# Attention products regrouped within a block, and the order of w_down against gate and up pieces

**Profiler page.** How to read it: one execution, slowest core, us unless ns; L and a number is a source line. 1 busy time by engine, 2 the same in 40 slices (tenths; PEclk the granted TensorE clock), 3 DMA queues, 4 the chain that set the end, 5 groups by cost and what they waited for, 6 DMA issues and landing times.

```text
span 3271.6 us, 52254 instructions; the slowest of 8 cores (3260.9 to 3271.6 us)
## 1 busy us (share of the span) xinstructions
PE 2951.8 (90%) x19733; PEld 1497.7 (46%) x20096; DVE 1454.8 (44%) x2227; ACT 1253.2 (38%) x1516; POOL 96.1 (3%) x188
## 2 busy tenths in 40 slices
PE   2167999999999998999999999969989999999996
PEld 0023355555555554555555555544434444444442
DVE  2145355555656547534343434367323333333327
ACT  0235555555555555555555555534200000000002
POOL 0000000000000000000000000000000000000000
PEclk7679999999999999999999999979999999999998
DMA  9943547677686745232323233344763444444425
GB/s 176 182 92 46 116 94 165 117 155 126 150 131 149 107 88 120 57 64 62 64 60 67 60 65 62 70 92 149 154 111 55 77 76 75 76 76 76 75 61 195
DMA packets 86082, 326.39 MB, mean 100 GB/s; under 512 B 24656, under 2 KB 43344, under 8 KB 58192
## 3 DMA queue, kind: packets, MB, share of 16 engines
q0 software_dynamic: 24768, 220.47, 37.7%
q1 hardware_dynamic: 59344, 89.98, 9.8%
q10 hardware_dynamic: 1728, 12.58, 1.9%
HBM read 449.03 MB, written 21.00 MB: 144 GB/s over the span
## 4 chain that ended last, share of the span: by engine, by line
PE 82%; DMA 6%; DVE 4%; issue 3%; another core or an unknown queue 2%; ACT 2%; SPq 1%; POOL 0%; DVEq 0%; ACTq 0%; POOLq 0%
PE ps L661 14%; PE ps L627 13%; PE ps L630 13%; PE ps L750 9%; PE ps L646 9%; PE ps L765 9%; PE ps L742 9%; PE ps L714 3%; DMA r_scr<-r 2%; PE ps L601 1%; DMA tab_scr<-tabstb 1%; DMA gub<-w_gate_up 1%; PE ps L588 1%; DMA rba<-r_scr 1%
## 5 line engine op out<-in xcount | busy, mean ns | idle before, releaser
L923 ACT ACTIVATE Eb<-ps 128x1024 bf16<-128x1024 f32 x512 | 495.6, 1020 | 390.0 <-PE ps L661 371.2
L923 ACT ACTIVATE Ea<-ps 128x1024 bf16<-128x1024 f32 x512 | 495.8, 1021 | 382.8 <-PE ps L661 361.9
L1183 DVE TENSOR_TENSOR oacc<-ps,oacc 128x774 f32<-128x774 f32 x240 | 231.0, 962 | 243.7 <-PE ps L661 243.2
L627 PE MATMUL ps<-xTb,wk 128*128 128x512 bf16 x961 | 233.1, 385 | 8.8 <-DVE rt L1157 3.7
L630 PE MATMUL ps<-wv,xTa 128*128 128x512 bf16 x962 | 228.3, 380 | 9.1 <-DVE Vpa L1168 2.5
L630 PE MATMUL ps<-wv,xTb 128*128 128x512 bf16 x960 | 228.8, 380 | 3.9 <-DVE rt L1160 0.6
L627 PE MATMUL ps<-xTa,wk 128*128 128x512 bf16 x963 | 228.4, 380 | 3.2
L966 ACT ACTIVATE sgta<-ps 128x512 f32<-128x512 f32 x44 | 26.3, 597 | 517.7 <-PE ps L742 517.7
L1334 DVE TENSOR_TENSOR acc<-ps,acc 128x512 f32<-128x512 f32 x288 | 196.9, 690 | 52.4 <-DVE acc L1334 36.3
L646 PE MATMUL ps<-qT,Kcb 64*128 64x512 bf16 x512 | 176.6, 385 | 28.0 <-ACT Eb L923 7.1
L646 PE MATMUL ps<-qT,Kca 64*128 64x512 bf16 x512 | 174.8, 383 | 22.6 <-ACT Ea L923 3.7
(11 more groups left out here) (235 smaller groups left out, 3536.9 us busy)
## 6 DMA issues: line engine op xcount, KB each, us to landing
gub<-w_gate_up POOLq DMA_DIRECT2D x44, 1024.0 KB, 10.4
xTb<-xT POOLq DMA_DIRECT2D x16, 2048.0 KB, 26.8
xTa<-xT POOLq DMA_DIRECT2D x15, 2048.0 KB, 16.5
xtoka<-x_all POOLq DMA_DIRECT2D x26, 1024.0 KB, 7.0
xtokb<-x_all POOLq DMA_DIRECT2D x26, 1024.0 KB, 7.1
wda<-w_down POOLq DMA_DIRECT2D x12, 1024.0 KB, 16.6
wdb<-w_down POOLq DMA_DIRECT2D x10, 1024.0 KB, 20.3
gm<-w_gmlp POOLq DMA_DIRECT2D x4, 2048.0 KB, 29.3
```

The costliest lines, as they stand in the source:

```text
L627: ins = e.matmul(ps[:, bank, :], wk[:, u // 2, k, (u % 2) * 128:(u % 2 + 1) * 128], X[:, k, :], start=k == 0, stop=k == KC - 1)
L923: e.activation(Eb[s // 2 % 2][:, 2 * (s % 2) + i, :], ps[:, 2 * i:2 * i + 2, :].rearrange("p a b -> p (a b)"), AF.Exp, scale=0.125).then_i ...
L1183: e.tensor_tensor(o2, p2, o2, ALU.add)
```

**Starting point.**

| what | us |
|---|---|
| median of 3 runs | 3276.79 |
| lowest and highest run | 3268.57, 3294.72 |
| the profiled execution's own time | 3273.47 |
| its span on the slowest core (core 6) | 3271.6 |
| spans of the 8 cores | 3260.9 to 3271.6 |
| TensorE busy on that core | 2951.8 (90%) |
| VectorE, ScalarE busy | 1454.8 (44%), 1253.2 (38%) |

**Task.**

```python
def one_block(q_blk):
    s = jnp.einsum('bhiqd,bhikd->bhiqk', q_blk, k,
                   preferred_element_type=jnp.float32) * scale
    p = jax.nn.softmax(s, axis=-1)
    w = p[:, :, 0] - lam * p[:, :, 1]
    return jnp.einsum('bhqk,bhkd->bhqd', w.astype(v.dtype), v)
...
f = (jax.nn.silu(h @ w_gate[l]) * (h @ w_up[l])) @ w_down[l]
x = x + _rmsnorm(f, post_ffn_g[l])
```

**Patch.**

`values` is no longer cut: all 32 products stand in the first slot. `kv_half` becomes `kv_part`: 11 of a unit's 16 products stand in the second slot, the last 5 in the next first slot. The semaphore `av_mm` counts blocks instead of half blocks, and the waits on it follow. The wait for the scaled second w_v now asks for three of its four parts ahead of the 11 products. On POOL's queue w_down group 0 is asked for after pieces 5 and 6, and group 1 after piece 11, where both stood ahead of piece 5.

```diff
-        e.wait_ge(d_hb, NT)
-        for b in range(2):
-            e.wait_ge(x1_out[b], 64)
-        load_down(0)
-        e.wait_ge(x1_ready, NT)
-        load_down(1)
         for p in range(NGU, 4 * NG):
             e.wait_ge(u_mm if (p - NGU) % 2 else g_mm, last_use(p - NGU))
             load_piece(p)
+            if p == 6:
+                e.wait_ge(d_hb, NT)
+                for b in range(2):
+                    e.wait_ge(x1_out[b], 64)
+                load_down(0)
+            if p == 11:
+                e.wait_ge(x1_ready, NT)
+                load_down(1)
...
-        def kv_half(j, u, half):
+        def kv_part(j, u, half):
...
-                e.wait_ge(wv_scaled, 4 * (j // NCH) + 2 * half + 2)
-            for k in range(8 * half, 8 * half + 8):
+                e.wait_ge(wv_scaled, 4 * (j // NCH) + half + 3)
+            for k in range(11 * half, 16 if half else 11):
...
-        def values(n, part):
+        def values(n):
...
-            for m in range(4 * part, 4 * part + 4):
+            for m in range(8):
...
             if e2 == 0:
-                if s >= 1 and (b >= 1 or j >= 1) and (j < LAST or b == 0):
-                    kv_half(j + 1 if b else j, (b - 1) % 8, 1)
+                if (b >= 1 or j >= 1) and (j < LAST or b == 0):
+                    kv_part(j + 1 if b else j, (b - 1) % 8, 1)
                 if s >= 2:
-                    values(s // 2 - 1, 0)
-            else:
-                if s >= 2:
-                    values(s // 2 - 1, 1)
-                if j < LAST:
-                    kv_half(j + 1, b, 0)
+                    values(s // 2 - 1)
+            elif j < LAST:
+                kv_part(j + 1, b, 0)
...
                 if i == 0 and s % 2 == 0 and s >= 4:
-                    e.wait_ge(av_mm, s - 2)
+                    e.wait_ge(av_mm, s // 2 - 1)
...
-            e.wait_ge(av_mm, 2 * n + 2)
+            e.wait_ge(av_mm, n + 1)
```

More of the change, by code:

```diff
@@ L648, in scores @@
                          start=True, stop=True).then_inc(sc_mm, 1)
-        def values(n, part):
+        def values(n):
             j, h = n // 8, n % 8 // 2
             e.wait_ge(exp_done, 4 * n + 4)
-            if part == 0 and n >= 1:
+            if n >= 1:
                 e.wait_ge(oacc_ev, n)
-            if n % 8 == 0 and part == 0:
+            if n % 8 == 0:
                 e.wait_ge(kv_read, 8 * j + 8)
-            for m in range(4 * part, 4 * part + 4):
+            for m in range(8):
                 for kt in range(4):
@@ L665, in _ @@
         for u in range(8):
-            kv_half(0, u, 0)
-            kv_half(0, u, 1)
+            kv_part(0, u, 0)
+            kv_part(0, u, 1)
         e.wait_ge(u_mul, 16)
@@ L678, in _ @@
             if e2 == 0:
-                if s >= 1 and (b >= 1 or j >= 1) and (j < LAST or b == 0):
-                    kv_half(j + 1 if b else j, (b - 1) % 8, 1)
+                if (b >= 1 or j >= 1) and (j < LAST or b == 0):
+                    kv_part(j + 1 if b else j, (b - 1) % 8, 1)
                 if s >= 2:
-                    values(s // 2 - 1, 0)
-            else:
-                if s >= 2:
-                    values(s // 2 - 1, 1)
-                if j < LAST:
-                    kv_half(j + 1, b, 0)
-        values(8 * NW - 1, 0)
-        values(8 * NW - 1, 1)
+                    values(s // 2 - 1)
+            elif j < LAST:
+                kv_part(j + 1, b, 0)
+        values(8 * NW - 1)
         def out_half(t, heads):
```

**Predicted.** TensorE, 82% of the chain, was taken as the bound, with a 0.29 us wait per attention block. Terms of 68.4 + 0 - 1 + 4 + 13.6 = 85.0 us off 3273.47 gave 3188.5, stated as 3190; range 3174 to 3222.

**Outcome.** Faster: a run takes 3.1% less time than it did.

The changed kernel takes 3185.02 us (median of 4 runs), the kernel before 3285.76 (median of 4 on the same chip): a ratio of 0.9693, 95% interval 0.9626 to 0.9759. The forecast was 3190. In some executions, of either kernel, the cores of one die show a lower granted clock throughout and the time is longer (here one of the changed kernel's four, 3696.69 us, at a mean of 0.81); ratios leave these out.

A forecast was written before the change was run, and what follows sets the result against it.

The forecast's parts named there:

- The block: Attention blocks: the second pair of scores no longer waits for ScalarE; 0.29 us less in each of 236, 68.4 us.
- The 0.8 us of ScalarE's slack: Shortest attention slot: two exponentials done 2.43 us after its first scores, needed at 3.25, so ScalarE has 0.8 us spare.
- The blocks that VectorE sets: Ten blocks between the long attention stretches: VectorE's unchanged work sets their length; 0 gained, from 1 lost to 1 gained.
- Keys: Key pieces behind the store of r in shorter windows: 1 us lost in one or two windows.
- The fear of 48 us: Bound and rival: key pieces late in all 13 windows, 48 us lost, time 3236; chance 0.05.
- The last window: Attention's last window: VectorE starts earlier and its waits for ScalarE's root go; 4 us gained, between 0 and 7.1.
- w_down: Gate and up products: TensorE's stop for piece 5 behind w_down transfers goes; 13.6 us gained, bounds 0 and 13.6.
- The sum: Whole kernel: 68.4 + 0 - 1 + 4 + 13.6 = 85.0 us gained.
- the wait that moves to another slot: Rival in attention blocks: the first slot's second pair waits as before, blocks gain nothing, time 3256; chance 0.05.
- piece 7: Rival at gate and up products: the wait moves to this piece behind group 0, 3202 at worst; chance 0.06.
- the slower-side rival: Attention stage: denser work is granted less clock; at 0.948 the 85 us are gone, below that slower; chance 0.02.
- the rule of the Trainium skill: Attention stage: dense matmuls on three or more cores bring a die to 13/16 clock, some 360 us more, near 3550.

The follow-up runs named there:

- third_buffer: The kernel before, order of products untouched, with a third buffer for exponentials in windows 0 to 13; ratio 0.9923 to the kernel before.
- whole_units: The changed kernel with units not cut: value products alone in the first slot, all 16 unit products in the second; ratio 0.9763 to the kernel before.
- split6: The changed kernel with a unit cut in 6 and 10 products instead of 11 and 5; ratio 1.0086 to the kernel before.
- attn_only: The changed kernel without its w_down part: w_down groups 0 and 1 ahead of piece 5 again; two comparable runs took 3196.92 and 3202.29 us.
- after_again: The changed kernel, unaltered, measured once more beside the kernel before; ratio 0.970 to the kernel before.
- store_first: The changed kernel with POOL asking for the chunk of x in windows 1 to 13 only after r's store has landed; ratio 0.9947 to the kernel before.

**Why the prediction was right, point by point.**

**The block.** Right in cause and close in size. 0.305 us went where 0.29 was taken: by 236 blocks 72, not 68.4. The small rest is the switch of kind: I had priced 0.09 to 0.12 us for each, and the three orders of third_buffer, the changed kernel and whole_units, with three different numbers of switches, all make 6.55 to 6.56. A switch costs nothing that shows here; what I had read as its price must be part of the products' own time.

**The 0.8 us of ScalarE's slack.** Mis-sized: I ended the chain with the exponentials, at 2.43 us; to the scores that they release it is 2.64 (split6). The slack is 3.25 less 2.64, 0.6 us. It decided nothing at 11 and 5, but by the first figure 8 and 8 would have been free and 6 and 10 cheaper than it is.

**The blocks that VectorE sets.** Predicted 0, gained 1.4 over the 12 blocks of the table. VectorE is busy 75.56 of 93.61 us there; that it sets the pace, before and after, was read from such shares and not tested.

**Keys.** 1 us lost was taken. In the first stretch the 120 blocks make 786.6 at 6.555; the stretch is 791.31, so 4.7 were lost, in four blocks: two with the key waits of the list above (0.7 and 1.3 us), two where TensorE stopped with no releaser named ("issue", 0.9 and 1.4 us). Before, the excess over 120 x 6.86 was 2.1. So 2.6 were lost against 1, and the stops, which no step had, are 2.3 of the 4.7; the waits for keys alone rose from 1.5 us on this core to 2.0. The fear of 48 us was out of proportion: 2 windows wait, not 13. The trace has a hint for the stop of 0.9 us: it ends 1.45 us after a 16 KB packet of the page's queue "q8 instruction", and that packet came 27.7 us after the one before it, the longest interval between 405 and 1230. Cores 0, 5 and 7 have a stop like it, 1.1 to 1.5 us behind the longest such interval. For the stop of 1.4 us there is no such packet, and the cause is open.

**The last window.** The one wrong step. 4 us were taken; core 4 gained 0.7. I expected VectorE's waits for ScalarE's root to go. They stayed: 7.2 us in 4 before on core 4, and now

```profile
DVE oacc L1221 <- ACT sm L911: 6.7, 4, 3.4
```

ScalarE runs its four exponentials in a row there (x4, 3.77 us), released by scores instead of value products, and the root stands behind them as it did. The second half of my term, an earlier first add, came (3.78 us after the window's first scores, where it was 5.38), but 1.5 us were lost again to the clock before the next add. The 32 value products now all stand behind the two scores that wait for ScalarE (1.11 and 0.52 us). The second row is the windows view over these products:

```profile
2050.97 3.50 PE L663 MATMUL ps<-Vpb,Ea 128*128 128x129 bf16 x32
```

```profile
2050.97:2054.40 3.43, 3.43 (x32) 3.33 (x33) 0.00 (x0) 1.17 (x2) 0.00 (x0) 0.53 0.99 174
```

3.50 us instead of 1.98: the granted clock is 0.53, near its lower level of 1.2 GHz. On core 6 the same products after the same two waits took 1.97 at 1.00:

```profile
2044.99 1.97 PE L663 MATMUL ps<-Vpb,Ea 128*128 128x129 bf16 x32
```

```profile
2044.99:2046.89 1.90, 1.90 (x32) 1.79 (x33) 0.00 (x0) 1.17 (x2) 0.00 (x0) 1.00 1.43 341
```

That core's last window fell from 70.86 to 65.0, 5.8 us gained, and its waits for the root from 6.5 us in 3 (I had counted 1.86 for each) to 4.3 in 4. Core 0, the other one that kept 1.00 there, gained 3.9; the six whose clock fell, to 0.53 to 0.66 over these products, gained 0.7 to 2.2. So the term of 4 fits the cores that kept their clock, and the slowest core didn't. That the clock is the whole of the difference wasn't tested.

**w_down.** 13.6 taken, 12.1 gained on core 4 (12.0 by attn_only, which has the stop), and 13.2 on core 6, from which the 13.6 was read. Pieces 5, 6 and 7 are all on time.

**The sum.** 85.0 was forecast and 81.8 stand in the stages touched; 4.6 more came from the stage ahead of attention, which moves between executions. That the total came within 5 us is in part luck: those 4.6 us have nothing to do with the change, and 3.6 too little for the blocks stands against 3.3 and 1.5 too much for the last window and w_down. Not in my sum at all: 1.6 us lost between the first scores and block (0,2). There, behind waits for ScalarE, TensorE ran the first unit's part at a granted 0.56 and 0.50 on core 4, eight products before and eleven after:

```profile
405.29 3.28 PE L627 MATMUL ps<-xTb,wk 128*128 128x512 bf16 x8
```

```profile
400.73 4.88 PE L629 MATMUL ps<-xTb,wk 128*128 128x512 bf16 x11
```

On core 0, where the eleven took 2.55 us, this stage became 0.6 us shorter. Of the rivals, the wait that moves to another slot is real but needs a cut like split6; piece 7 is on time; the clock is 1.00 in both long stretches with TensorE busy 97 and 98% of them, so neither the slower-side rival nor the rule of the Trainium skill (page "TensorE: Matmul & The Clock Gate", section "Seeing it yourself") showed itself in this execution.

**What to carry to other kernels.**

Look at the distance between starts of like instructions, not at the list of waits: a wait that recurs in every block hid inside overlapping matmul records, and 0.3 us by 236 was most of this gain. To find its cause, ask what releases the engine that is late (here a buffer two blocks old), and test it with one more buffer before trusting a new order. Before a slot is cut shorter, measure the whole chain through the other engine, from first input to the instruction it releases: here 2.64 us, 0.2 more than the sum of the operations.

**What the runs showed of the hardware that I had not expected.**

- Switching between kinds of products (64-row scores, 512-column units, 129-column values) costs TensorE nothing that can be measured: 6.55 to 6.56 us a block in three orders, with six, five and four groups of products.
- About 0.15 us pass from the end of an exponential to the scores that it releases (704.97 to 705.12 in split6).
- SP waits up to 31 us for the store of r beside the chunk of x (after_again), and still up to 17.6 with the chunk held back (store_first), the last 11 of 15.8 us in one window with the core's DMA engines idle.
- The same two waits (1.11 and 0.52 us) left TensorE at a granted 0.53 on one core and at 1.00 on another of the same execution.
- In windows 1 to 12 engines stop for 0.9 to 5.9 us with no releaser that the records name, in the stops read here with the core's DMA engines almost idle (a share of 0.17 and 0.00 on core 4 of the changed kernel). One kind ends 1.1 to 1.5 us after a late packet of the instruction queue; for the rest, why is open.
